# An encoder layer on eight cores: x loaded once and turned back on TensorE, gate rows in four column groups

**Profile.** How to read it: one execution, slowest core, us unless ns; L and a number is a source line. 1 busy time by engine, 2 the same in 40 slices (tenths; PEclk the granted TensorE clock), 3 DMA queues, 4 the chain that set the end, 5 groups by cost and what they waited for, 6 DMA issues and landing times.

```text
span 555.9 us, 5171 instructions; the slowest of 8 cores (552.4 to 555.9 us)
## 1 busy us (share of the span) xinstructions
PE 436.5 (79%) x2134; PEld 187.8 (34%) x2134; DVE 43.8 (8%) x71; ACT 83.5 (15%) x145; POOL 57.6 (10%) x61
## 2 busy tenths in 40 slices
PE   2999999699999999977768667667775666666764
PEld 0263566577554444322222222222221221221212
DVE  0602433300000000000000000000000000000001
ACT  3403444533111111100000000100000000000000
POOL 3010466554011000000000000000000000000000
PEclk9999999799999999998998999999999999999997
DMA  8999999999999999999999999999999999999992
GB/s 236 332 336 339 337 338 343 330 341 337 343 334 341 341 340 341 342 344 330 344 338 333 339 331 329 343 328 332 341 329 332 335 340 327 338 338 336 332 331 88
DMA packets 25944, 182.20 MB, mean 328 GB/s; under 512 B 3008, under 2 KB 3520, under 8 KB 4032
## 3 DMA queue, kind: packets, MB, share of 16 engines
q1 hardware_dynamic: 25920, 181.87, 97.3%
HBM read 181.33 MB, written 0.52 MB: 327 GB/s over the span
## 4 chain that ended last, share of the span: by engine, by line
DMA 58%; PE 35%; ACT 2%; POOL 2%; issue 1%; DVE 1%; SPq 0%; POOLq 0%; DVEq 0%
DMA raw<-weights 56%; PE ps L655 17%; PE ps L830 5%; PE ps L840 3%; PE ps L661 3%; DMA raw<-x_turned 2%; PE ps L747 2%; POOL xs_lo L299 2%; PE ps L674 1%; PE ps L783 1%; PE ps L787 1%; PE ps L785 1%; PE ps L770 0%; ACT xs_hi L351 0%; PE ps L758 0%
## 5 line engine op out<-in xcount | busy, mean ns | idle before, releaser
L655 PE MATMUL ps<-raw,h_stat 128*64 128x512 f32 x768 | 185.0, 612 | 50.5 <-DMA raw<-weights 50.3
L655 PE MATMUL ps<-raw,aT 128*64 128x512 f32 x352 | 85.0, 604 | 44.9 <-DMA raw<-weights 44.9
L655 PEld LDWEIGHTS ps<-raw,h_stat 128*64 128x64 f32 x768 | 50.6, 138 | 159.4 <-issue 79.9
L655 PEld LDWEIGHTS ps<-raw,aT 128*64 128x64 f32 x352 | 22.5, 136 | 101.9 <-DMA raw<-weights 53.4
L299 POOL TENSOR_TENSOR xs_lo<-raw,xs_hi 128x512 fp32r<-128x512 f32 x32 | 44.7, 1412 | 54.1 <-ACT xs_hi L351 54.1
L466 ACT ACTIVATE rows<-ps,root 128x512 f32<-128x512 f32 x22 | 15.1, 687 | 188.9 <-PE ps L655 188.9
L305 POOL TENSOR_TENSOR wide<-res,cols_sb 128x256 f32<-128x256 f32 x4 | 2.5, 612 | 368.8 <-DVE res L533 368.8
L661 PEld LDWEIGHTS ps<-fold,rows 128*128 128x128 f32 x240 | 29.0, 191 | 25.1 <-issue 22.7
L661 PE MATMUL ps<-fold,rows 128*128 128x64 f32 x240 | 33.1, 281 | 0.7 <-ACT rows L487 0.7
L689 PE MATMUL ps<-raw,gate_w 128*4 128x512 f32 x32 | 15.3, 640 | 10.3 <-DMA raw<-x_turned 10.3
L632 DVE TENSOR_TENSOR aT<-ps,wide 128x256 f32<-128x256 f32 x11 | 4.7, 425 | 233.8 <-PE ps L661 233.8
(11 more groups left out here) (99 smaller groups left out, 232.0 us busy)
## 6 DMA issues: line engine op xcount, KB each, us to landing
raw<-weights SPq DMA_DIRECT2D x163, 1024.0 KB, 9.3
raw<-x_turned SPq DMA_DIRECT2D x4, 1024.0 KB, 10.2
raw<-x_by_quarter SPq DMA_DIRECT2D x4, 1024.0 KB, 9.2
raw<-weights SPq DMA_DIRECT2D x2, 512.0 KB, 8.2
res<-x_own SPq DMA_DIRECT2D x1, 512.0 KB, 4.8
out<-wide SPq DMA_DIRECT2D x4, 128.0 KB, 1.9
masks_sb<-masks SPq DMA_DIRECT2D x1, 384.0 KB, 10.5
cols_sb<-cols SPq DMA_DIRECT2D x1, 58.0 KB, 1.9
```

Of the source, the lines that this page charges most:

```text
L655: ins = nc.tensor.matmul(ps[half(b), bank, :], stat[:, first + b, :], block_of(u, b, BANK), start=start, stop=stop, skip_group_check=True)
```

**Starting point.**

| what | value |
|---|---|
| median of 3 runs | 557.6 us (556.38 to 576.79) |
| profiled execution: its time, its span | 557.58 us, 555.9 us |
| TensorE busy | 436.5 us (79% of the span) |
| ScalarE, VectorE, GpSimd busy | 83.5, 43.8, 57.6 us |
| HBM read, mean rate | 181.33 MB, 327 GB/s over the span |
| DMA in 125 to 250 us | share of the engines 0.99 to 1.01, 336 to 343 GB/s |
| TensorE busy in 150 to 225 us, 300 to 400 us | 75.00 us of 75, 69.11 us of 100 |
| landing of a 1024 KB weight tile, three in flight | 9.3 us |

**Reference program.**

```python
# x: (1, 512, 2048); 4 heads of 256; D_FF = 5632; one layer, float32
h = _rmsnorm(x, norm_mix)
proj = h @ w_in                                   # q, k, v: 1024 each; f_logit: 4
q = heads(proj[..., :A]) * HEAD_DIM ** -0.5
k, v = heads(proj[..., A:2*A]), heads(proj[..., 2*A:3*A])
cum = jnp.cumsum(jax.nn.log_sigmoid(proj[..., 3*A:] + b_f), axis=1)
logits = q @ k.T + cum[t] - cum[s]                # per head, s <= t
p = softmax(where(mask, logits, -inf))
x = x + merge_heads(p @ v) @ w_out
h = _rmsnorm(x, norm_ffn)
g, u = split(h @ w_gate_up)
x = x + (silu(g) * u) @ w_down
return _rmsnorm(x, final_norm)
```

**Change tried.** The plain layout of x is no longer loaded. The queries' weights come first, and turned x comes among the key tiles and keeps its four slots until the value stage, where TensorE transposes it block by block (four 128x128 transposes for each of 16 blocks) into two PSUM banks; ScalarE takes the high part and VectorE the low part from there. Each quarter's gate rows are four products in four column groups of TensorE, added up later by the matmul that turns them. The squares of x are formed and added block by block between the key tiles. The running sums of the gates (decay) are plain fp32 products instead of pairs of fp32r ones, and come after most of the scores.

```diff
-LOADS = [("xT", j) for j in range(HELD)] + [("w", n) for n in range(V0 // 2)]
-for q in range(HELD):
-    LOADS += [("x", q), ("w", V0 // 2 + 2 * q), ("w", V0 // 2 + 2 * q + 1)]
-LOADS += [("w", n) for n in range(O0 // 2, TILES)]
+KEY_LOADS = [("w", K0 // 2), ("w", K0 // 2 + 1)]
+for quarter_of_x in range(HELD):
+    KEY_LOADS += [("xT", quarter_of_x), ("w", K0 // 2 + 2 + quarter_of_x)]
+LOADS = [("w", n) for n in range(K0 // 2)] + KEY_LOADS + [("w", n) for n in range(K0 // 2 + 2 + HELD, TILES)]
...
 def freed_at(load):
     kind, n = load
     if kind == "xT":
-        return K0 // 2 + 2 * n + BEHIND + 1.5
-    if kind == "x":
-        return V0 // 2 + 2 * n + 1.5
-    return n + (BEHIND if n >= V0 // 2 else 0)
+        return 92 + 10.8 * n
+    if n < K0 // 2:
+        return 10 + 2.5 * n
+    if n < V0 // 2:
+        return 32 + 6 * (n - K0 // 2)
+    if n < O0 // 2:
+        return 92 + 5.4 * (n - V0 // 2 + 1)
+    return 140 + 1.8 * (n - O0 // 2)
...
+        x_squares = between_h[:, 1, :]
...
+        squared_x = squares.rearrange("p (m s) -> p m s", s=S)
...
-                elif kind == "xT":
-                    sp.wait_ge(s_lo, PER_CHUNK * (n + 1))
                 else:
-                    sp.wait_ge(s_lo, ND + PER_CHUNK * (n + 1))
+                    sp.wait_ge(x_back, PER_CHUNK * (n + 1))
...
             def stream_lo(i):
-                k = i % ND
                 pool.wait_ge(s_hi, i + 1)
-                x_part = xT_of(k) if i < ND else x_of(k)
-                hi_part, lo_part = (as_x(t[:, i % STREAM, :], i) for t in (xs_hi, xs_lo))
-                nc.gpsimd.tensor_tensor(out=lo_part, in0=x_part, in1=f32(hi_part), op=ALU.subtract).then_inc(s_lo, 1)
+                nc.gpsimd.tensor_tensor(out=xs_lo[:, i % STREAM, :], in0=xT_of(i), in1=f32(xs_hi[:, i % STREAM, :]),
+                                        op=ALU.subtract).then_inc(s_lo, 1)
...
+            for i in range(ND):
                 stream_lo(i)
+                if i == 11:
+                    pool.wait_ge(x_mean_ready, 1)
+                    nc.gpsimd.tensor_tensor(out=x_root[:], in0=x_mean[:], in1=minus_half[:].broadcast_to([P, NS]),
+                                            op=ALU.pow).then_inc(x_rooted, 1)
...
+            def square_x(k):
+                xT_here(k)
+                act.wait_ge(summed, 1)
+                if k >= 2:
+                    act.wait_ge(squares_added, k - 1)
+                nc.scalar.activation(squared_x[:, k % 2, :], xT_of(k), ACT.Square).then_inc(xT_squared, 1)
             def stream_hi(i):
-                k = i % ND
                 if i >= STREAM:
                     act.wait_ge(s_used, i - STREAM + 1)
-                if i >= ND and k % PER_CHUNK == 0:
-                    load = ("x", k // PER_CHUNK)
-                    act.wait_ge(slot_in[SLOT[load]], 16 * LANDINGS[load])
-                nc.scalar.activation(as_x(xs_hi[:, i % STREAM, :], i), xT_of(k) if i < ND else x_of(k),
+                if i >= ND:
+                    act.wait_ge(x_back, i - ND + 1)
+                else:
+                    xT_here(i)
+                nc.scalar.activation(xs_hi[:, i % STREAM, :], xT_of(i) if i < ND else ps[:, X_BACK[i % 2], :],
                                      ACT.Copy).then_inc(s_hi, 1)
...
+            take_k(0)
+            take_k(1)
+            take_kT(0)
+            take_kT(1)
+            blocks_hi(0, 4)
+            take_k(2)
+            quarter_squared(0)
+            take_kT(2)
+            take_k(3)
+            blocks_hi(4, 8)
+            take_kT(3)
+            take_k(4)
+            quarter_squared(1)
+            take_kT(4)
+            blocks_hi(8, 10)
+            take_k(5)
+            quarter_squared(2)
+            blocks_hi(10, 11)
+            take_kT(5)
+            blocks_hi(11, 12)
+            quarter_squared(3)
+            take_gate_rows()
+            take_k(6)
+            blocks_hi(12, 13)
+            take_kT(6)
+            take_k(7)
+            blocks_hi(13, 14)
+            take_kT(7)
+            blocks_hi(14, ND)
+            softplus()
...
             for m in range(2):
-                stream_hi(ND + 1 + m)
+                stream_hi(ND + m)
                 exponents(m)
-            stream_hi(ND + STREAM - 1)
             for m in range(2):
                 take_pT(m)
+                stream_hi(ND + 2 + m)
...
+            def stream_lo(k):
+                dve.wait_ge(s_hi, ND + k + 1)
+                nc.vector.tensor_tensor(xs_lo[:, k % STREAM, :], ps[:, X_BACK[k % 2], :],
+                                        f32(xs_hi[:, k % STREAM, :]), ALU.subtract).then_inc(x_lo, 1)
...
+            dve.wait_ge(const_set, 9)
+            nc.vector.tensor_reduce(of_group[:], ident[:].rearrange("p (g c) -> p c g", c=GROUP)[:, 0:H, :],
+                                    AXIS.X, ALU.add).then_inc(grouped, 1)
+            nc.vector.tensor_tensor(gate_w[:, :, 0:H], gate_w_in, gain_mix.unsqueeze(2).broadcast_to([P, ND, H]),
                                     ALU.mult).then_inc(gate_v, 1)
...
+            def add_square(k):
+                dve.wait_ge(xT_squared, k + 1)
+                if k == 0:
+                    dve.wait_ge(unit_used, K0)
+                    nc.vector.tensor_copy(x_squares, squared_x[:, 0, :]).then_inc(squares_added, 1)
+                    return
+                dve.wait_ge(squares_added, k)
...
+            for m in range(K_TILES):
+                gain_k(m)
+                take_kT(m)
+                if m in (1, 3, 4, 5):
+                    t = max(m - 2, 0)
+                    for k in range(PER_CHUNK * t, PER_CHUNK * (t + 1)):
+                        add_square(k)
+                if m == K_TILES - 3:
+                    dve.wait_ge(x_summed, 1)
+                    nc.vector.tensor_scalar(x_mean[:], ps[:, X_SUM, 0:NS], 1.0 / D, RMS_EPS, ALU.mult,
+                                            ALU.add).then_inc(x_mean_ready, 1)
             gate_logits()
-            log_gates()
-            decay_parts()
-            dve.wait_ge(unit_used, K0)
             dve.wait_ge(root_row, 1)
             nc.vector.tensor_copy(x_root_row, ps[:, ROOT_ROW, :]).then_inc(root_taken, 1)
-            for m in range(1, K_TILES + 1):
-                gain_k(m - 1)
-                take_kT(m - 1)
-                if m in (2, 3):
-                    mask(m - 2)
+            log_gates()
+            for m in range(2):
+                mask(m)
...
+            def gate_rows(t):
+                load = ("xT", t)
+                pe.wait_ge(slot_in[SLOT[load]], 16 * LANDINGS[load])
                 for k in range(t * PER_CHUNK, (t + 1) * PER_CHUNK):
-                    ins = nc.tensor.matmul(ps[0:H, GATE, :], gate_w[:, k, :], xT_of(k),
-                                           start=k == 0, stop=k == ND - 1)
+                    first = k % PER_CHUNK * GROUP
+                    ins = nc.tensor.matmul(ps[first:first + GROUP, GATE, :], gate_w[:, k, :], xT_of(k),
+                                           start=t == 0, stop=t == HELD - 1, skip_group_check=True)
                 if t == HELD - 1:
                     ins.then_inc(gate_done, 1)
...
+            def turn_gates():
+                pe.wait_ge(gate_taken, 1)
+                pe.wait_ge(x_mean_ready, 1)
+                pe.wait_ge(grouped, 1)
+                for j in range(NS):
+                    ins = nc.tensor.matmul(ps[:, GATE_TURN, j * H:(j + 1) * H], halves[:, j * P:(j + 1) * P],
+                                           of_group[:], start=True, stop=True)
+                ins.then_inc(gate_turned, 1)
...
             def decay():
-                pe.wait_ge(decay_l, 1)
-                pe.wait_ge(const_set, 9)
+                pe.wait_ge(gate_v, 5)
+                pe.wait_ge(const_set, 10)
                 pe.wait_ge(root_taken, 1)
+                gates = squares.rearrange("p (j m) -> p j m", j=NS)
                 for m in range(2):
                     for j in reversed(range(NS)):
-                        first, width = (NS - 1 - j) * P, max((j + 1) * P, 2 * P)
-                        for part in (decay_hi, decay_lo):
-                            ins = nc.tensor.matmul(ps[:, DECAY[m], 0:width], part[:, j, m * P:(m + 1) * P],
-                                                   later[:, first:first + width],
-                                                   start=j == NS - 1 and part is decay_hi,
-                                                   stop=j == 0 and part is decay_lo, skip_group_check=True)
+                        first, width = (NS - 1 - j) * P, (j + 1) * P
+                        ins = nc.tensor.matmul(ps[:, DECAY[m], 0:width], gates[:, j, m * P:(m + 1) * P],
+                                               later[:, first:first + width], start=j == NS - 1, stop=j == 0,
+                                               skip_group_check=True)
                     ins.then_inc(decayed, 1)
...
+            both = range(2)
+            keys(0)
+            keys(1)
```

(177 more changed lines are left out.)

23 lines of the change are left out of this document (6 added, 17 removed).

**Effect.** The kernel now needs 3.2% more time.

The changed kernel took 574.64 us (median of 4 runs, 571.56 to 575.55) against 557.49 us: ratio 1.0319, interval 1.0296 to 1.0341, so 3.2% slower, where 551.5 us and about 1% faster had been forecast. In some executions the cores of one die run at a lower granted clock and the time is some per cent longer; the medians here are over all executions, the ratios and intervals over those without it, so that they need not divide out exactly. The changed kernel reads 4 MB less (177.14 MB instead of 181.33). TensorE is hardly busier (440.0 us instead of 436.5), VectorE is (57.2 instead of 43.8), GpSimd less so (34.5 instead of 57.6); what costs time is when things happen.

What follows compares the result with a forecast made beforehand. The prediction took the weight stream as the bound, with 545 us as floor if all 12.4 us of loads were saved. With values ending about where they did, it counted 5 to 6 us gained: 551.5 us, range 545 to 558.

Steps and rivals of the forecast that it cites:

- Step 1: Whole kernel: the weight stream bounds it; leaving out four 1 MiB loads of plain x saves 12.4 us, floor 545 us.
- Step 2: Ring of 17 slots: 41 tiles can be issued when values end; a stream four tiles ahead would stop on full slots.
- Step 3: Start of TensorE's work: gate rows shrink from 15.31 us to an estimated 4 us; queries are done near 31 us.
- Step 4: Keys and scores: last score at 90 to 95 us instead of 98, first weigh at 97 to 101 instead of 104.59.
- Step 5: Value stage: turning x back costs 6.4 us, over 5 inside the value loop; values end at 147 to 151 us.
- Step 6: After the values: 41 tiles landed, not 38, 9 us less data, minus about 4 us to restart; together 5 to 6 us.
- The way to slower: Added ScalarE and VectorE order holds each weigh, values end 10 us later, about 562 us; slower by over 2%: 0.03.

**Why the prediction was wrong.**

**Main cause of the outcome.** Before the change, the squares of x and the gates were worked off early, while TensorE did gate rows and queries. Now turned x comes among the key tiles, the chain of squares and additions holds TensorE ahead of the last two key tiles, and the gates' chain (softplus, decay) holds it among the last scores. Together they cost 20 us at the start of the values. With twelve of the sixteen squares and additions left out the kernel was at 1.003 of the kernel before, with the gates left out behind their rows at 1.007, and with both left out at 0.9825, against 1.0214 for the changed kernel on the chip of that last run. In those runs TensorE's first product of x with the probabilities starts at 109.5, 114.3 and 101.3 us in a typical core, instead of 121.0 (121.5 on the chip of the main result). Late values free slots late; the weight stream stands on a full ring (151, 184 and 262 GB/s from 100 to 175 us, about 31 us of stream lost against the 12.4 us that four loads fewer save), and its lost time is the time of the kernel. What no run tried is to keep all this work and take it off TensorE's path, so how much of the 3.2% another order of the queues would give back stays open.

**Step 1, the weight stream bounds the kernel and four loads are worth 12.4 us: borne out as far as it was tested.** With both chains left out the time was 557.4 us, 10.6 below the 568.0 of the kernel before on that chip. But that run also leaves out work that the kernel before does (its decay products alone took TensorE 2.8 us), so the 10.6 us are not the loads' alone. With turning back put into the kernel before, the same four loads fewer gained nothing, since its values ended later.

**Step 2, a ring of 17 slots ties the end to the end of the values: right.** SyncE's queue waited 58.7 us for TensorE in the changed kernel (41.9 behind value products, 16.8 behind the first transposes of x), 1.9 us before. In the typical core the values ended 20.6 us later (150.1 to 170.7) and the span was 17.1 us longer. In every profile taken, of whichever kernel, the typical core ended 400 to 409 us after its last value product, wherever that stood between 149 and 171 us.

**Step 3, TensorE gains at the start, gate rows shrink to 4 us and queries are done near 31 us: right in kind.** Gate rows took 4 x 1.06 us instead of 15.31, and the first score started at 49.10 instead of 64.22 us. The queries took longer than said: the first key product came at 38.24 us (52.42 before).

**Step 4, the last score at 90 to 95 us and the first weigh at 97 to 101 us: this step failed.** They came at 113.3 and 121.8 us. The sum counted TensorE's own work and when tiles land and named "a softplus chain", but gave the two chains no time on ScalarE and VectorE. It was short even without them: with both chains left out, the decay's 4.6 us among them, a typical core ended its last score at 94.0 us and started the first weigh at 101.3, so the decay that the sum counted in had no room in 90 to 95 us. And the keys were not held by tiles mixed with turned x, the last of which was put near 69 us: it had landed by about 61, and from 49.1 to 76.8 us TensorE never waited longer than 0.70 us. What held it instead:

- The squares. Each of 16 blocks is squared on ScalarE into one of two buffers and added on VectorE, and in the traces each of these engines works through its instructions in the program's order, so the takes of key tiles and the squares stand behind each other. The last quarter of x had landed by about 61 us, and its first square began at 81.03, 20 us later: between landing and square it stood in the queues. In the rows of the changed kernel L347 is the square, L585 the addition, L543 and L550 take a turned key tile: the one that TensorE had finished at 76.8 us was taken at 79.25, behind four additions. ScalarE and then VectorE:

```profile
81.03 1.13 ACT L347 ACTIVATE squares_ring<-raw 128x512 f32<-128x512 f32 x2
83.11 0.63 ACT L347 ACTIVATE squares_ring<-raw 128x512 f32<-128x512 f32 x1 [0.94 <-DVE between_h L585]
83.90 0.63 ACT L347 ACTIVATE squares_ring<-raw 128x512 f32<-128x512 f32 x1 [0.17 <-DVE between_h L585]
```

```profile
75.33 4.01 DVE L585 TENSOR_TENSOR between_h<-between_h,squares_ring 128x512 f32<-128x512 f32 x4 [1.35 <-ACT squares_ring L347]
79.25 0.69 DVE L543 TENSOR_TENSOR wide<-ps,cols_sb 128x512 f32<-128x512 f32 x1
80.64 0.69 DVE L550 TENSOR_TENSOR qk_lo<-wide,qk_hi 128x512 fp32r<-128x512 f32 x1 [0.70 <-ACT qk_hi L381]
81.68 3.73 DVE L585 TENSOR_TENSOR between_h<-between_h,squares_ring 128x512 f32<-128x512 f32 x4 [0.35 <-ACT squares_ring L347]
```

  TensorE had done what stands ahead of the sum at 76.8 us and waited 8.70 us for it. After that its granted clock was 0.50 from 85 to 92 us, the lower of its two levels (1.2 GHz): the next key tile took 3.68 us, where a key tile takes 1.94 at the higher one, and the sum 1.87 instead of 0.95. With twelve squares and additions left out the wait was gone, the clock behind the sum was 1.00, and the first weigh came 11.5 us earlier. That the queues and not the place of the sum are at fault is shown by the run that moved the sum behind a key tile and a score: the wait before it fell from 8.70 to 1.61 us, but the score waited 2.75 us for VectorE, VectorE's last addition ended no earlier (86.4 us against 85.4), and no gain could be told in the time (1.0173 with an interval of 1.0095 to 1.0251).
- The gates. In ScalarE's queue softplus stands behind the last high part of x and starts at 102.47 us, with a table load (ACT_TABLE_LOAD in its rows) of 1.28 us. The decay starts at 105.96 us after a wait of 0.96, and takes 4.58 us, as estimated; two masks and the softmax follow, with one more table load:

```profile
102.93 1.28 ACT L412 ACT_TABLE_LOAD   x1
...
114.45 1.28 ACT L386 ACT_TABLE_LOAD   x1
```

  With the gates left out behind their rows the first weigh came 6.7 us earlier. That is about the wait, the decay products and the second table load (0.96 + 4.58 + 1.28 = 6.8 us), which that run did not need; the kernel before pays this load as well, at 97.54 us.

**Step 5, turning x back costs over 5 us inside the value loop: right.** From the first weigh to the last value product the profiled core took 49.0 us instead of 43.7. With turning back alone put into the kernel before, four loads fewer and the later values cancelled: the time was 1.0009 of it (0.9977 to 1.0041).

**Step 6, a stopped stream has more tiles landed when the values end and gains 5 to 6 us: smaller, and hard to tell.** From the last value product to the end a typical core took 400.1 us instead of 403.6, where the single cores spread from 397 to 402 us after the change and from 401 to 408 before. No row shows by itself the about 4 us that the sum took off for freeing a slot and starting again. The gain could not make up 20 us.

**The way to slower** that the prediction gave was the added order of ScalarE and VectorE (squares, sum, softplus, blocks read from PSUM), which would hold each weigh, end the values 10 us later and make about 562 us. It named the right work and the right engines. But the weighs ran as planned, the hold was ahead of the first one, and the values ended 20 us later; and the forecast gave anything slower by over 2% a chance of 0.03 and ended its range at 558 us.

**What to carry to other kernels.**

Where a stream through a ring of slots bounds a kernel, a tile that is read again later is paid for in slots, and the saving arrives only if the last user of those slots comes earlier by as much. When a load is moved later, price everything that hangs on it on every engine, in queue order: here two side chains that had run beside TensorE's first 50 us, but for a few us of products, became 20 us of the critical path. To know whether a wait is the cause or a sign, move the waiting instruction and see whether another takes its place.

**What the runs showed of the hardware.**

VectorE's additions took longer when GpSimd worked. Single additions of the changed kernel:

```profile
58.14 0.69 DVE L585 TENSOR_TENSOR between_h<-between_h,squares_ring 128x512 f32<-128x512 f32 x1
...
67.10 1.59 DVE L585 TENSOR_TENSOR between_h<-between_h,squares_ring 128x512 f32<-128x512 f32 x1
68.80 1.60 DVE L585 TENSOR_TENSOR between_h<-between_h,squares_ring 128x512 f32<-128x512 f32 x1
```

And GpSimd's subtractions beside them:

```profile
65.17 1.28 POOL L295 TENSOR_TENSOR xs_lo<-raw,xs_hi 128x512 fp32r<-128x512 f32 x1
66.40 1.74 POOL L295 TENSOR_TENSOR xs_lo<-raw,xs_hi 128x512 fp32r<-128x512 f32 x1
68.10 1.74 POOL L295 TENSOR_TENSOR xs_lo<-raw,xs_hi 128x512 fp32r<-128x512 f32 x1
```

With GpSimd idle an addition took 0.69 us. The two that began while GpSimd made low parts took 1.59 and 1.60, and GpSimd's subtractions 1.74 instead of 1.28. The Trainium skill, page "SBUF — State Buffer", section "SBUF: two separate sides", says that a VectorE operation with two SBUF inputs and a GpSimd operation that reads SBUF lock each other out for a whole instruction. These rows agree. Four of the 15 additions were so long (1.59, 1.60, 1.62 and 1.34 us), by which an estimated 3.4 us of the squares' chain are this; it was not tried by itself.
